# Cross attention's scores and values as three matmuls of high and low parts, with the upper token half first

**Trace summary.** One profiled execution on the slowest core, in us unless ns is written; L12 is line 12 of the kernel. 1 busy time (PEld: TensorE's weight loads), 2 busy tenths in 40 slices (PEclk: granted clock), 3 DMA queues, 4 the chain that ended last, 5 costly groups with the idle time before them and its releaser, 6 DMA issues.

```text
span 1462.5 us, 19713 instructions
## 1 busy us (share of the span) xinstructions
PE 1423.2 (97%) x7144; PEld 1188.5 (81%) x7144; DVE 756.8 (52%) x1173; ACT 607.2 (42%) x1251; POOL 815.4 (56%) x619
## 2 busy tenths in 40 slices
PE   7999999999999989999999999999999999999998
PEld 7999999766888768887687888888888888767886
DVE  5185048586884765756136842333333333243868
ACT  6111112576642655335246543333333333434454
POOL 1585445001863265530235587777777775599753
PEclk9999999999999999999999999999999999999999
DMA  5452112000025174350124433323333224933353
GB/s 219 153 167 78 45 48 63 0 1 1 14 68 208 41 249 150 94 188 0 58 72 161 127 102 104 106 95 107 109 108 108 95 83 149 366 99 89 100 207 153
DMA packets 119031, 160.29 MB, mean 110 GB/s; under 512 B 9120, under 2 KB 70816, under 8 KB 118944
## 3 DMA queue, kind: packets, MB, share of 16 engines
q1 hardware_dynamic: 115216, 148.93, 30.9%
q10 hardware_dynamic: 3728, 10.24, 1.9%
HBM read 122.17 MB, written 36.96 MB: 109 GB/s over the span
## 4 chain that ended last, share of the span: by engine, by line
PE 84%; DVE 6%; POOL 4%; ACT 3%; DMA 2%; issue 2%; POOLq 0%; SPq 0%; DVEq 0%; ACTq 0%
PE ps L1028 24%; PE ps L1030 24%; PE ps L1029 24%; PE ps L1024 5%; PE ps L1409 2%; PE ps L1384 2%; PE ps L1157 1%; DVE z L2517 1%; PE ps L1251 1%; DMA gain_b<-f_rows 1%; POOL wd L997 1%; PE ps L1185 1%; POOL w_lo L901 1%; PE ps L1229 1%; DVE sm L2392 1%
## 5 line engine op out<-in xcount | busy, mean ns | idle before, releaser
L1028 PE MATMUL ps<-w_hi,t_hi 128*128 128x352 f32 (+1 forms) x768 | 267.5, 348 | 2.6 <-DVE t_lo L2709 1.4
L1030 PE MATMUL ps<-w_hi,t_lo 128*128 128x352 f32 (+1 forms) x768 | 266.2, 347 | 0.0
L1029 PE MATMUL ps<-w_lo,t_hi 128*128 128x352 f32 (+1 forms) x768 | 265.7, 346 | 0.0
L1028 PEld LDWEIGHTS ps<-w_hi,t_hi 128*128 128x128 f32 x768 | 144.7, 188 | 15.2 <-DVE t_lo L2709 2.2
L1029 PEld LDWEIGHTS ps<-w_lo,t_hi 128*128 128x128 f32 x768 | 144.7, 188 | 10.6
L1030 PEld LDWEIGHTS ps<-w_hi,t_lo 128*128 128x128 f32 x768 | 144.7, 188 | 10.4
L806 POOL TENSOR_TENSOR w_hi<-raw,zero 128x352 fp32r<-128x352 f32 (+1 forms) x68 | 57.7, 849 | 110.8 <-PE ps L1030 110.4
L917 POOL TENSOR_TENSOR w_lo<-raw,w_hi 128x512 fp32r<-128x512 f32 x32 | 41.6, 1313 | 108.3 <-ACT w_hi L1960 108.3
L1678 ACT ACTIVATE z<-ps 128x352 f32 x48 | 22.4, 466 | 162.0 <-PE ps L1030 161.5
L2823 DVE TENSOR_TENSOR ev<-ps,ev 128x512 f32<-128x512 f32 x21 | 14.5, 691 | 143.8 <-PE ps L1030 143.8
L810 POOL TENSOR_TENSOR w_lo<-raw,w_hi 128x352 fp32r<-128x352 f32 (+1 forms) x68 | 77.0, 1133 | 5.4
(11 more groups left out here) (330 smaller groups left out, 3940.7 us busy)
## 6 DMA issues: line engine op xcount, KB each, us to landing
raw_a<-in_ffn_w_gu_dram SPq DMA_DIRECT2D x44, 256.0 KB, 3.2
raw_b<-in_ffn_w_gu_dram SPq DMA_DIRECT2D x44, 256.0 KB, 3.2
f_rows<-fs SPq DMA_DIRECT2D x44, 256.0 KB, 3.7
raw<-in_w_in_dram SPq DMA_DIRECT2D x60, 176.0 KB, 2.3
gain_b<-f_rows SPq DMA_DIRECT2D x39, 256.0 KB, 2.7
tables<-f_rows SPq DMA_DIRECT2D x38, 256.0 KB, 2.6
f_rows<-fa SPq DMA_DIRECT2D x33, 256.0 KB, 3.4
raw<-in_xa_wkv_dram SPq DMA_DIRECT2D x32, 256.0 KB, 3.7
```

Source lines behind the costliest of these rows:

```text
L1028: nc.tensor.matmul(out, a_hi, b_hi, start=start, stop=False, skip_group_check=onto)
L1029: nc.tensor.matmul(out, a_hi, b_lo, start=False, stop=False, skip_group_check=onto)
L1030: return nc.tensor.matmul(out, a_lo, b_hi, start=False, stop=stop, skip_group_check=onto)
```

**Starting point.**

| what | value |
| --- | --- |
| time, median of 3 (lowest to highest) | 1461.96 us (1461.23 to 1463.47) |
| the profiled execution: its time, its span | 1464.3 us, 1462.5 us |
| TensorE matmul busy | 1423.2 us, 97% of the span |
| VectorE, ScalarE, GpSimd busy | 756.8, 607.2, 815.4 us |
| granted TensorE clock, mean | 0.997 |
| step from one float32r matmul of 512 columns to the next in the query products (chain of waits) | 0.23 us |
| TensorE idle before the first scores, for the last join into `qX` (waits) | 0.8 us |
| first matmul of the output product (chain of waits) | at 694.12 us |
| values of the second half (chain of waits) | 13.81 us from 716.34 |

**Reference program.**

```python
h = rms_norm(x, norm_xa_pre[l])
mn = rms_norm(mem, norm_mem[l])
q = (h @ xa_wq[l]).reshape(B, S, XA_HEADS, XA_HEAD_DIM)          # 1024 tokens, 4 heads of 256
kv = (mn @ xa_wkv[l]).reshape(B, M, 2, XA_HEADS, XA_HEAD_DIM)    # 256 memory tokens
s = jnp.einsum('bshd,bmhd->bhsm', q, kv[:, :, 0]) * (XA_HEAD_DIM ** -0.5)
p = jax.nn.softmax(s, axis=-1)
xo = jnp.einsum('bhsm,bmhd->bshd', p, kv[:, :, 1]).reshape(B, S, D_MODEL) @ xa_wo[l]
x = x + rms_norm(xo, norm_xa_post[l])
```

**Patch.** Queries, keys, memory values and probabilities get high and low parts, and scores and values become three float32r matmuls. ScalarE makes the high parts, GpSimd the low parts of queries, keys and values, VectorE the low parts of the probabilities. The upper four token tiles are taken first. `x1` is read back after the last values product instead of before the output product's weights, from its own tensor in memory, and the two gain rows are loaded later. Cut to its core:

```diff
@@ buffers
-            [("ctx_f", [P, NK, S], F32)],
-             ("pTx", [P, NM, XH, 512], F32), ("px", [P, 2, XH, N_MEM], F32)],
+            [("pT_hi", [P, NM, XH, 512], F32R), ("pT_lo", [P, NM, XH, 512], F32R), ("y_2", [P, NT, D], F32),
+             ("vM_lo", [P, NM, D], F32R), ("kM_lo", [P, NK, N_MEM], F32R), ("kM_hi", [P, NK, N_MEM], F32R),
+             ("vM_hi", [P, NM, D], F32R), ("px", [P, 2, XH, N_MEM], F32)],
+            [("x1_10", [P, NT, D], F32), ("q_lo", [P, NK, S], F32R)],
...
+        def tile_at(v):
+            return (v + 4) % NT
+        def score_bank(v):
+            return 2 * ((v + 2) % 3)
+        def query_high(k, half):
+            return (t_hi, t_lo)[half][:, k, 512:1024]
+        def query_rows(n):
+            k, c = (n, LOWER) if n < 4 else (n - 4, UPPER) if n < 8 else (n - 4, UPPER) if n < 12 else (n - 8, LOWER)
+            return qX[:, k, c], query_high(k, 0 if c == UPPER else 1), q_lo[:, k, c]
@@ sync engine
-            sp.wait_ge(w_used, U_Q + 5 * RING)
-            sp.wait_ge(tok_low, TOK_LOW + 6)
-            for t in range(NT):
-                sp.dma_start(x1[:, t, :], x1_rows[t]).then_inc(x_in[t], 16)
-            for q in range(4):
-                piece(U_XO + q * NK, wo_v, slice((q % 2) * 512, (q % 2 + 1) * 512), 512)
+            for n in range(4 * NK):
+                q, k = divmod(n, NK)
+                if n == 2 * NK:
+                    sp.wait_ge(x_pv, 2 * NK)
+                    for v in range(NT):
+                        sp.dma_start(x1[:, v, :], x1_rows[tile_at(v)]).then_inc(x_in[v], 16)
+                load(U_XO + q * NK, k, raw[:, k % RING, :], wo_v[k, :, (q % 2) * 512:(q % 2 + 1) * 512])
@@ GpSimd
+            for n in range(7 * RING):
+                query_unit_low(n)
+                if 10 <= n < 18:
+                    key_value_low(n - 10)
+                if n >= 5 * RING:
+                    query_low(n - 5 * RING)
+            for n in range(8, 16):
+                query_low(n)
@@ TensorE
-            pe.wait_ge(q_joined, Q_JOINED + 20)
...
+                if v == 0:
+                    pe.wait_ge(q_joined, Q_JOINED + 16)
+                    pe.wait_ge(km_low, KM_LOW + 4)
+                    pe.wait_ge(qx_low, QX_LOW + 12)
+                elif v == 1:
+                    pe.wait_ge(q_joined, Q_JOINED + 20)
...
-                        last = nc.tensor.matmul(o, qX[:, 2 * h + kk, t * P:(t + 1) * P], kM[:, 2 * h + kk, :],
-                                                start=kk == 0, stop=kk == 1)
+                        last = three(o, query_high(k, half)[:, c], q_lo[:, k, v * P:(v + 1) * P],
+                                     kM_hi[:, k, :], kM_lo[:, k, :], kk == 0, kk == 1)
...
-                        last = nc.tensor.matmul(ps[:, 6 + d % 2, :], vM[:, mm, d * P:(d + 1) * P], pTx[:, mm, d // 2, :],
-                                                start=mm == 0, stop=mm == NM - 1)
+                        last = three(ps[:, 6 + d % 2, :], vM_hi[:, mm, w], vM_lo[:, mm, w],
+                                     pT_hi[:, mm, d // 2, :], pT_lo[:, mm, d // 2, :], mm == 0, mm == NM - 1)
...
-            pe.wait_ge(x_pa, 7)
-            pe.wait_ge(x_pd, 7)
+            pe.wait_ge(x_pd, 14)
             quarter(0)
@@ ScalarE (first_probs copied one bank; the order around it is kept)
+            def probs_high(t):
+                for b in range(2):
+                    act.wait_ge(x_tr, 2 * t + b + 1)
+                    if t >= 4:
+                        act.wait_ge(x_pv, NK)
+                    nc.scalar.activation(pT_hi[:, :, 2 * b:2 * b + 2, (t % 4) * P:(t % 4 + 1) * P],
+                                         bank(mem_bank(t) + b).rearrange("p (h m i) -> p m h i", h=2, m=2),
+                                         ACT.Copy).then_inc(x_pa, 1)
             for t in range(4):
-                first_probs(t)
+                probs_high(t)
                 for h in range(XH):
                     mem_exp(t + 3, h)
@@ VectorE
+            def probs_low(t):
+                for b in range(2):
+                    dve.wait_ge(x_pa, 2 * t + b + 1)
+                    c = slice((t % 4) * P, (t % 4 + 1) * P)
+                    nc.vector.tensor_tensor(pT_lo[:, :, 2 * b:2 * b + 2, c],
+                                            bank(mem_bank(t) + b).rearrange("p (h m i) -> p m h i", h=2, m=2),
+                                            pT_hi[:, :, 2 * b:2 * b + 2, c].bitcast(F32), ALU.subtract).then_inc(x_pd, 1)
             for t in range(4):
                 normalise(t)
                 mem_max(t + 2)
-                last_probs(t)
+                probs_low(t)
```

More of the change, by code:

```diff
@@ L248, in build @@
         states = H["states"]
-        ctx_f = H["ctx_f"]
         qdec = [rkT, rqT]
@@ L268, in build @@
              ("m_hi", [P, NK, N_MEM], F32R), ("m_lo", [P, NK, N_MEM], F32R), ("mem_t", [P, NM, D], F32)],
-            [("x1_2", [P, NT, D], F32), ("y_2", [P, NT, D], F32), ("vM_2", [P, NM, D], F32), ("kM_2", [P, NK, N_MEM], F32),
-             ("pTx", [P, NM, XH, 512], F32), ("px", [P, 2, XH, N_MEM], F32)],
+            [("pT_hi", [P, NM, XH, 512], F32R), ("pT_lo", [P, NM, XH, 512], F32R), ("y_2", [P, NT, D], F32),
+             ("vM_lo", [P, NM, D], F32R), ("kM_lo", [P, NK, N_MEM], F32R), ("kM_hi", [P, NK, N_MEM], F32R),
+             ("vM_hi", [P, NM, D], F32R), ("px", [P, 2, XH, N_MEM], F32)],
             [("x1_3", [P, NT, D], F32), ("qX", [P, NK, S], F32)],
+            [("x1_10", [P, NT, D], F32), ("q_lo", [P, NK, S], F32R)],
             [("tq_sum", [P, 4, 512], F32), ("x1_9", [P, 2, D], F32), ("tq_hi", [P, 4, 512], F32R),
@@ L288, in build @@
             Z[n] for n in ("z", "ropet", "rope_a", "rope_b", "junk_c", "qtab", "pTw", "powers"))
-        m_hi, m_lo, mem_t, pTx, px, qX, x1, y, vM, kM = (
-            Z[n] for n in ("m_hi", "m_lo", "mem_t", "pTx", "px", "qX", "x1", "y", "vM", "kM"))
+        m_hi, m_lo, mem_t, pT_hi, pT_lo, px, qX, q_lo, x1, y, vM, vM_hi, vM_lo, kM, kM_hi, kM_lo = (
+            Z[n] for n in ("m_hi", "m_lo", "mem_t", "pT_hi", "pT_lo", "px", "qX", "q_lo", "x1", "y", "vM", "vM_hi", "vM_lo",
+                           "kM", "kM_hi", "kM_lo"))
         tok_t2, ws, tok_t3, fa, fs, raw_b, ev, tok_t4, wa = (
@@ L435, in build @@
         x1_out, X1_OUT = pow_in, 16
+        qx_high, qx_low, km_high, km_low, QX_HIGH, QX_LOW, KM_HIGH, KM_LOW = a_n, mixed, part_out, part_in, NT, NT, NT, NT
         win_v = w_in[0].rearrange("(k p) m -> k p m", p=P)
@@ L445, in build @@
         x1_rows = nc.dram_tensor("x1_rows", [NT, P, D], F32).ap()
+        x1_mid = nc.dram_tensor("x1_mid", [NT, P, D], F32).ap()
         w_sums = nc.dram_tensor("w_sums", [len(WEIGHT_SUMS), RING, P, 512], F32).ap()
@@ L535, in sum_home, with probs_of, key_value_part @@
             return high[:, :, c], low[:, :, c]
-        def probs_of(t):
-            n = t % 4
+        def tile_at(v):
+            return (v + 4) % NT
+        def probs_of(v):
+            n = v % 4
             if n < 2:
                 return px[:, n, :, :].rearrange("p (k h) m -> p k h m", k=2)
-            return ctx_f[:, 2 * (n - 2):2 * (n - 1), 512:1024].rearrange("p k (h m) -> p k h m", h=2)
+            return (gain_a, gain_b)[n - 2][:, :].rearrange("p (k h m) -> p k h m", k=2, h=2)
+        def score_bank(v):
+            return 2 * ((v + 2) % 3)
+        UPPER, LOWER = slice(0, 512), slice(512, 1024)
+        def query_high(k, half):
[3 more added lines that the diff above has]
+            return qX[:, k, c], query_high(k, 0 if c == UPPER else 1), q_lo[:, k, c]
+        def key_value_part(n):
+            if n < 4:
+                k = slice(2 * n, 2 * n + 2)
+                return kM[:, k, :], kM_hi[:, k, :], kM_lo[:, k, :]
+            mm, c = (n - 4) // 2, slice(n % 2 * 512, (n % 2 + 1) * 512)
+            return vM[:, mm, c], vM_hi[:, mm, c], vM_lo[:, mm, c]
         def turned_values(n):
@@ L724, in rows_kept @@
                 sp.wait_ge(added, NT + t + 1)
-                sp.dma_start(x1_rows[t], x1[:, t, :]).then_inc(x1_saved[t // 4], 16)
+                sp.dma_start(x1_mid[t], x1[:, t, :]).then_inc(x1_saved[t // 4], 16)
             chunk_in(0)
@@ L782, in _ @@
                     sp.wait_ge(x1_saved[1], 64)
-                    sp.dma_start(x1_8[:, :, :], x1_rows[0:4].rearrange("t p d -> p t d")).then_inc(x1_back[0], 16)
-                    sp.dma_start(x1_7[:, :, :], x1_rows[4:6].rearrange("t p d -> p t d")).then_inc(x1_back[1], 16)
-                    sp.dma_start(x1_6[:, :, :], x1_rows[6:8].rearrange("t p d -> p t d")).then_inc(x1_back[2], 16)
+                    sp.dma_start(x1_8[:, :, :], x1_mid[0:4].rearrange("t p d -> p t d")).then_inc(x1_back[0], 16)
+                    sp.dma_start(x1_7[:, :, :], x1_mid[4:6].rearrange("t p d -> p t d")).then_inc(x1_back[1], 16)
+                    sp.dma_start(x1_6[:, :, :], x1_mid[6:8].rearrange("t p d -> p t d")).then_inc(x1_back[2], 16)
             for t in range(NT - 1):
```

(90 more changed lines are left out.)

**Predicted.** TensorE set the pace in cross attention before; the change adds a loop between ScalarE and VectorE. +11 to the first output quarter, -2.7 for the second values half and +1 for GpSimd gave about +9: 1471 us, range 1465 to 1477.

**Outcome.** Run time went up by 0.91%.

The changed kernel took 1476.28 us (median of 4, 1475.55 to 1477.85) against 1462.72 before (1461.23 to 1463.52): 13.6 us more, a ratio of 1.0091, 95% interval 1.0077 to 1.0106. The time lies in the forecast range, near its upper end.

A forecast was written before the change was run, and what follows sets the result against it.

The forecast's parts named there:

- a loop between ScalarE and VectorE: Cross attention: low parts, high copies, exponentials and maxima run in series, about 7.6 us a tile against 4.3; first values +6.
- The cheaper matmuls: Cross attention on TensorE: value products 0.88 to 0.70 us, scores 0.44 to roughly 0.36 us.
- +11 us from the first scores to the first output quarter: Cross attention: +6 for the loop, +3 to 4 for tile 6, +2 to 3 for low parts of tiles 4 to 6.
- the exponentials and the maximum of tile 6 ahead of the first mixed copy: After the loop: these stand ahead of the first mixed copy and delay it, +3 to 4 us.
- the low parts of tiles 4 to 6: After the loop: these low parts of the probabilities delay the first output quarter, +2 to 3 us.
- The two delays: Before the first output quarter: tile 6's exponentials and maximum, +3 to 4 us, and low parts of tiles 4 to 6, +2 to 3.
- the busier GpSimd: Ahead of the scores: GpSimd's added work costs +1 us.
- Three matmuls in place of two passes: Value products: 0.70 us instead of 0.88, about 2.8 us less per token half; -2.7 counted for the second values half.
- The 0.8 us wait ahead of the scores: Before the scores in cross attention: TensorE's wait of 0.8 us goes.
- The way to the other side: Cross attention: ScalarE and VectorE overlap more, loop near 4.3 us, all TensorE savings show: 1452 us; faster by over 0.2% 0.06.

**Why the direction and the size came out, and which terms did not.**

**Main cause.** The change made the kernel 13.6 us slower by two things that add up, the larger of which is GpSimd's work. With GpSimd's 24 subtractions for the low parts of queries, keys and values left out, the kernel took 1465.8 us instead of 1476.3: 10.4 us. (Such a kernel leaves these low parts out of its result; it only measures what they cost.) The other is a loop between ScalarE and VectorE: with ScalarE's high copies put ahead of the exponentials alone, the kernel took 1470.4: 6 us. With that edit, GpSimd's next weights held back and the subtractions left out it took 1460.9, 2.2 us less than before the change: nothing else of size was added. Read from that end, the order is the same: GpSimd's part is worth 9.4 us (1470.4 to 1460.9) and the loop 4.9 (1465.8 to 1460.9). The cheaper matmuls are real: with the loop shortened and the weights held, the stretch from the first scores to the first output product took 46.7 us instead of 49.1, and the second half's values and the first quarter around them 35.7 instead of 37.4.

**The loop.** The prediction said that VectorE's low parts, ScalarE's high copies and the exponentials would run in series, 7.6 us a tile instead of 4.3. The mechanism is right: the trace after shows that round in the chain of waits, and moving ScalarE's high copies ahead of the exponentials brought it to 4.0 us. Its size was off: a round took 6.46 us. The forecast took an exponential and the reading of its accumulator in series, 0.675 us, but they overlap, and one follows another in 0.45 us; the two high copies took 1.1 us with VectorE's first subtraction in their shadow.

**The stretch up to the first output quarter.** The prediction gave +11 us from the first scores to the first output quarter, and the traces show +10.0, but the agreement is partly luck. The forecast was +6 for the loop, +3 to 4 for the exponentials and the maximum of tile 6 ahead of the first mixed copy, and +2 to 3 for the low parts of tiles 4 to 6. Without GpSimd's subtractions the loop came near its forecast, +4.7: the first values stood 37.1 us after the last query matmul instead of 32.4, where the forecast had 38 instead of 32. The two delays did not come in that size: from the first values to the first output product, where they should have stood, the kernel took 19.4 us after (18.1 without the subtractions) against 17.9 before, so +1.5 (+0.2) where +5 to 7 was forecast; how much of that the cheaper values paid for was not separated. Without the subtractions the whole stretch grew by 5.9 us. The other 4.2 of the 10.0 went with them: in that stretch the traces show them holding up one VectorE instruction, which the prediction did not have. So two terms that were too large were made up for by a wait that was not forecast.

**GpSimd, the term that failed.** The prediction put the busier GpSimd at +1 us, ahead of the scores. It cost 10.4. The trace before shows GpSimd busy for 13.4 of 24 us (598 to 622); after, it was busy for 23.8 of those 24 and had no gap from about 600 to 659.6 us. The cost has two parts. First, the query products up to the first scores took 87.3 us, and 80.2 without the subtractions; of those 7.1 us TensorE's list of waits holds 5.2, 3.6 for weights' low parts and 1.6 for the queries'; the rest has no name there. Second, after the first maximum, VectorE's scaling of 128x4 numbers took 5.47 us instead of 0.17. It began at 654.18 and ended when GpSimd ran out of work at 659.6; holding GpSimd's next four subtractions back made it 0.49 us (with that edit alone the kernel took 1474.1). What went wrong in the forecast is that GpSimd's work stood there as one small term without a working, and that nothing was said of what VectorE would do beside it. The rows give the working: before the change a weight unit came every 2.8 us, and two subtractions in that time fit at 1.3 us each, but not at the 2.2 that one took beside a busy VectorE.

The Trainium skill's page "SBUF — State Buffer", section "Who interferes with whom", says that GpSimd and a VectorE instruction with two SBUF inputs, or in a mode that uses both ports, exclude each other for the whole instruction. The traces agree: the normalise took 2.20 us beside GpSimd and 1.23 without, and a GpSimd subtraction 2.2 us beside VectorE's sums and 1.3 without. They also show more than the page: the small scaling waited not for one GpSimd instruction of 1.25 us but through a run of them. That it ran in a mode that uses both ports no trace shows.

**The savings.** Three matmuls in place of two passes were put at 2.8 us less for each half's values. The second half with its quarter gave 1.7: in the chain of waits the handover of a product to ScalarE and VectorE, 0.61 and 0.70 us, now stands between the values, where TensorE waits for a bank. The 0.8 us wait ahead of the scores did go, but only where GpSimd's subtractions were left out does it show (80.2 against 81.1 us up to the first scores).

**The way to the other side.** The prediction's case for a faster kernel was that the loop stays near 4.3 us, 1452 us. With the loop at 4.0 the kernel still took 1465 to 1470 us, because GpSimd's part stood; and without that, 1460.9. That the savings alone could have carried 10 us was an overestimate.

**What stays open.** A version that keeps all subtractions and wins was not found. Starting those of keys and values 11 us earlier changed nothing (1465.0 against 1465.1 us), as the last eight weight units and the queries' low parts fill GpSimd by themselves from 623 us on. Why the executions with the high copies first spread over 1465.6 to 1471.9 us was not tested; the trace of one of them shows the scaling at 0.47 us for the first tile and 2.57 for the second. In that trace, as in the one of 5.47 us, the scaling began 0.4 us before GpSimd's next run, so how long it is held may differ from one execution to the next.

**What to carry to other kernels.**

When a copy becomes a subtraction of another engine's result, look at what stands ahead of that result in the other engine's list: an order that cost nothing before can close a loop, and one swap can open it again (6.46 to 4.0 us a tile here). Work given to an engine with free time has to be added up per stage at the durations that it shows under load, and then held against what its neighbour does at that moment: 24 subtractions that were put at 1 us cost 10.4, on the two engines that waited for GpSimd. A busy time that falls beside a time that rises says that the matmuls were not the question.

**What the runs showed of the hardware.**

A VectorE instruction on 128x4 numbers, 0.17 us by itself, took 5.47 us while GpSimd ran subtractions back to back, and ended with the last of them. It need not last that long: in the kernel with the high copies first, GpSimd's weights held back and the subtractions left out one took 1.18 us and ended in the middle of such a run. A VectorE product of 128x1024 elements with both inputs in SBUF got through in 2.20 us beside the same kind of work.

In the kernel after, TensorE's granted clock was 0.80 from 661.65 to 687.78 us, in the loop, and 0.50 in its part from 664 to 666 us, after TensorE had sat idle for 4.5 us. The matmuls of 256 columns that followed came at steps of 0.21 us and then of 0.12 again, so at the lower and the higher of its two levels (1.2 and 2.4 GHz); the same stretch of the kernel before was at 1.00. TensorE waited for VectorE there, and this cost little: that round took 6.74 us (VectorE's low parts at 666.91 and 673.65), the next 6.46. In the kernel with the high copies first, GpSimd's weights held back and the subtractions left out, where the loop was short, a fall to 0.62 after 1.94 us of idling cost 1.5 us. TensorE's line of work, kernel after:

```profile
663.14 1.97 PE L1077 MATMUL ps<-ident,px 128*128 128x128 f32 x8 [4.50 <-DVE px L2784]
...
668.32 0.41 PE L1082 MATMUL ps<-kM_lo,t_hi 128*128 128x256 f32 x1
668.54 0.41 PE L1083 MATMUL ps<-kM_hi,q_lo 128*128 128x256 f32 x1
...
669.18 0.28 PE L1081 MATMUL ps<-kM_hi,t_hi 128*128 128x256 f32 x1
669.30 0.28 PE L1082 MATMUL ps<-kM_lo,t_hi 128*128 128x256 f32 x1
```
